# TensorE's four passes over the mixing stage: unrolled code turned into a loop on the engine

**Profiler page.** One profiled execution on the slowest core, in us unless ns is written; L12 is line 12 of the kernel. 1 busy time (PEld: TensorE's weight loads), 2 busy tenths in 40 slices (PEclk: granted clock), 3 DMA queues, 4 the chain that ended last, 5 costly groups with the idle time before them and its releaser, 6 DMA issues.

```text
span 1932.4 us, 35840 instructions
## 1 busy us (share of the span) xinstructions
PE 1901.5 (98%) x13774; PEld 1805.6 (93%) x13774; DVE 1099.8 (57%) x1287; ACT 897.5 (46%) x1159; POOL 74.9 (4%) x103
## 2 busy tenths in 40 slices
PE   6999999999999999999999998999999999999998
PEld 6999999999999999999999888999999999988886
DVE  5555555645655466444554556666666666755545
ACT  5444445444544455443434455454444554544443
POOL 4600000000000000000000000000000000000000
PEclk9999999999999999999999998999999999999999
DMA  6655655566555655565665754666666666565554
GB/s 206 197 174 165 181 172 172 174 175 175 170 179 170 177 166 180 170 191 190 185 191 190 256 177 142 182 183 181 183 184 183 179 182 183 182 214 190 192 189 141
DMA packets 166294, 351.35 MB, mean 182 GB/s; under 512 B 12916, under 2 KB 13517, under 8 KB 165581
## 3 DMA queue, kind: packets, MB, share of 16 engines
q1 hardware_dynamic: 165005, 344.40, 58.5%
q10 hardware_dynamic: 848, 4.79, 0.6%
q0 software_dynamic: 368, 1.09, 0.2%
HBM read 348.12 MB, written 2.12 MB: 181 GB/s over the span
## 4 chain that ended last, share of the span: by engine, by line
issue 59%; PE 39%; SPq 0%; POOLq 0%; DVE 0%; DMA 0%; ACT 0%; POOL 0%; DVEq 0%; ACTq 0%
PE ps L1112 12%; PE ps L1114 12%; PE ps L1113 12%; PE ps L1174 1%; PE ps L1247 1%; PE ps L1224 0%; PE ps L1182 0%; DMA raw<-in_w_in 0%; POOLq L446 0%; PE ps L1223 0%; SPq L387 0%; POOL stat L447 0%; SPq L389 0%; PE ps L1230 0%; SPq L381 0%
## 5 line engine op out<-in xcount | busy, mean ns | idle before, releaser
L813 DVE TENSOR_TENSOR w_lo<-raw,w_hi 128x1024 fp32r<-128x1024 f32 x638 | 781.9, 1229 | 721.4 <-ACT w_hi L517 718.3
L517 ACT ACTIVATE w_hi<-raw 128x1024 fp32r<-128x1024 f32 x640 | 676.3, 1059 | 841.7 <-PE ps L1114 681.8
L1112 PE MATMUL ps<-h_hi,w_hi 128*128 128x256 f32 x3200 | 908.3, 284 | 0.0
L1114 PE MATMUL ps<-h_hi,w_lo 128*128 128x256 f32 x3200 | 905.7, 283 | 0.0
L1113 PE MATMUL ps<-h_lo,w_hi 128*128 128x256 f32 x3200 | 905.7, 283 | 0.0
L1112 PEld LDWEIGHTS ps<-h_hi,w_hi 128*128 128x128 f32 x3200 | 614.5, 192 | 0.5
L1113 PEld LDWEIGHTS ps<-h_lo,w_hi 128*128 128x128 f32 x3200 | 614.5, 192 | 0.5
L1114 PEld LDWEIGHTS ps<-h_hi,w_lo 128*128 128x128 f32 x3200 | 614.3, 192 | 0.0
L1286 PE MATMUL ps<-w_hi,ks_hi 128*128 128x512 f32 x448 | 176.0, 393 | 0.2 <-DVE ks_lo L809 0.2
L1290 PE MATMUL ps<-w_lo,ks_hi 128*128 128x512 f32 x448 | 175.1, 391 | 0.0
L1286 PE MATMUL ps<-w_hi,ks_lo 128*128 128x512 f32 x448 | 138.7, 391 | 0.0
(11 more groups left out here) (166 smaller groups left out, 1381.0 us busy)
## 6 DMA issues: line engine op xcount, KB each, us to landing
raw<-in_w_in SPq DMA_DIRECT2D x288, 512.0 KB, 3.7
raw<-in_w_up SPq DMA_DIRECT2D x176, 512.0 KB, 4.1
raw<-in_w_down SPq DMA_DIRECT2D x88, 512.0 KB, 4.6
raw<-in_w_branch_m SPq DMA_DIRECT2D x32, 512.0 KB, 4.7
raw<-in_w_branch_a SPq DMA_DIRECT2D x32, 512.0 KB, 4.6
raw<-in_w_out SPq DMA_DIRECT2D x32, 512.0 KB, 3.8
x<-in_x ACTq DMA_DIRECT2D x1, 2048.0 KB, 11.6
gm<-in_x SPq DMA_DIRECT2D x3, 512.0 KB, 6.5
```

Source lines behind the costliest of these rows:

```text
L517: return nc.scalar.activation(out_ap, in_ap, ACT.Copy, scale=scale)
L813: nc.vector.tensor_tensor(w_lo[:, slot, :], raw[:, slot, :], w_hi[:, slot, :].bitcast(F32), ALU.subtract).then_inc(lo_done, 1)
L1112: nc.tensor.matmul(out_ap, stat_hi, mov_hi, start=start, stop=False, skip_group_check=True)
L1114: return nc.tensor.matmul(out_ap, stat_lo, mov_hi, start=False, stop=stop, skip_group_check=True)
```

**Starting point.**

- median of 3 runs: 1934.15 us (1934.03 to 1935.25)
- profiled execution, its own time: 1934.15 us
- its span: 1932.4 us
- TensorE matmul busy: 1901.5 us (98%)
- TensorE weight load busy: 1805.6 us (93%)
- VectorE busy: 1099.8 us (57%)
- ScalarE busy: 897.5 us (46%)
- granted TensorE clock, mean: 0.996 of full speed
- HBM read: 348.12 MB
- instructions: 35840

**Computes.**

```python
h = rmsnorm(x, g_pre_mix)
proj = h @ w_in
m_qk, m_v, m_o, m_if, a_q, a_k, a_v, merge = split(proj)
# branch M: causal convolution and silu of m_qk, chunkwise mLSTM over 8 heads,
#           head norm, times sigmoid(m_o), @ w_branch_m  -> y_m
# branch A: differential attention over 8 heads (ALiBi, block-causal),
#           head norm, @ w_branch_a                      -> y_a
g_m, g_a = split(sigmoid(merge))
mix = (g_m * y_m + g_a * y_a) @ w_out
x = x + rmsnorm(mix, g_post_mix)
h = rmsnorm(x, g_pre_ffn)
u = causal_dwconv(h @ w_up, width 3)
gate, val = split(u)
y = (gelu(gate) * val) @ w_down
x = x + rmsnorm(y, g_post_ffn)
```

**Patch.** TensorE's four passes over the mixing stage become a loop on the engine. The pass number `g` is then a register, so each count that depends on `g` is worked out in registers while the kernel runs, and the code of one pass is executed four times. The bodies of `ready`, `unit_channels` and `unit_tokens` are as before.

```diff
             last.then_inc(gates_psum, 1)
 
-            for g in range(TURNS_MIX):
+            with pe.Fori(0, TURNS_MIX) as g:
                 for u in range(U_MIX):
                     c = u // UNITS_CHUNK
                     if u % UNITS_CHUNK == 0:
```

**Forecast.** The prediction took TensorE to bound the kernel; with registers and jumps hidden behind queued matmuls, 1934.15 + 0 gave about 1934.5 us, within 1933 to 1943 us (faster 5%, within 0.2% 55%, slower 40%).

**After the run.** The edit cost 1.1% of the run time.

The changed kernel took 1956.44 us (median of 4 runs, 1954.53 to 1958.67) against 1934.7 us before (1934.03 to 1935.32): ratio 1.0108, interval 1.0094 to 1.0122, so the medians are 21.7 us apart. Three further executions of the changed kernel took 1954.32 to 1954.78 us. The forecast was 1934.5 us, no change.

A forecast was written before the change was run, and what follows sets the result against it.

The forecast's parts named there:

- TensorE bounds the kernel where the change acts: Mixing stage: TensorE is busy for all of each 194.5 us pass, at full clock; VectorE works 107 us, ScalarE 90.
- Register arithmetic for the waits costs nothing: Mixing stage: working out some twenty more wait values per pass in registers hides behind queued matmuls, 0 us.
- The jumps cost nothing, because the jumps of the branch and up-projection stages show no gap: Mixing loop: three taken jumps back cost 0 us, as in existing loops, whose 46.00 us turns run without a gap.
- The matmuls already issued may cover the fetch, wholly or in part: At the mixing loop's jumps: matmuls already queued may hide the fetch of code, wholly or partly; no size given.
- TensorE runs dry three times, 3 x 2.6 = 7.8 us, 11 us at most: Mixing loop: long body fetched again at each jump, 7.8 us slower, 1942 us, up to 11 us; slower given 40%.
- 58 packets are about what straight-line code of 13,774 pairs without repeats would need: Instruction queue, whole kernel before: its 0.95 MB in 58 packets taken as about the size of code without repeats.

**Why the prediction was wrong.**

The forecast was 1934.5 us, unchanged; the kernel took 1956.44 us, 21.7 us more than before.

The main cause: after each of the three jumps back TensorE stood still because the code of the long body was not at hand and had to be fetched again. Telling the sequencer at the top of each pass where the jump at its end would go, with nothing else changed, removed every stop in the mixing stage and brought the kernel from 1956.44 to 1938.2 us.

- **"TensorE bounds the kernel where the change acts": right.** What stopped it was paid in full. It was busy for all of a 194.7 us pass before; behind the first two jumps a pass took 201.7 us, and three such losses (7.0, 7.0 and 6.4 us in the profile) are the outcome.
- **"Register arithmetic for the waits costs nothing": right.** With the passes written out and the counts still in registers the kernel took 1933.97 us against 1934.87 us.
- **"The jumps cost nothing, because the jumps of the branch and up-projection stages show no gap": this is the step that failed.** It carried a price of 0 us from bodies of about 790 and 1,180 instructions over to one of about 2,920, where a jump cost 7.0 us. The branch stage itself shows that length decides: with its turn doubled to about 2,360 instructions, its one jump made a stop of 2.7 us and the kernel 4.3 us slower.
- **"The matmuls already issued may cover the fetch, wholly or in part": not wholly.** TensorE was still late by 2.83 us behind the first jump in the profile. Whether they covered a part stays open: no row shows how long a fetch takes from its request.
- **The rival, "TensorE runs dry three times, 3 x 2.6 = 7.8 us, 11 us at most", had the right cause and a third to a half of the size.** Its upper end, 1934 + 11 = 1945 us, lay outside the range given, 1933 to 1943 us. Two terms were missing. There were two stops for each jump, not one: at the first jump 2.83 us, then six matmuls, then 2.03 us. With the head of the loop placed at the start of a block of 256 instructions there was one stop for each jump, and the kernel took 1948.22 us; so in the changed kernel the head lay just ahead of the end of a block, and the block behind it had to be waited for as well. And the clock: the granted clock went from 1.00, which is 2.4 GHz, to 0.50, which is 1.2 GHz, behind the stop, and until it came back the matmuls started 0.21 us apart instead of 0.12. That cost 2.17 us at the first jump, nearly a third of its loss.
- **"58 packets are about what straight-line code of 13,774 pairs without repeats would need": misread.** The instruction queue moved 0.95 MB in 58 packets before, 16 KB each. The compiled program has about 14,900 instructions for TensorE, so a packet holds 256 of them, and 58 packets are the whole program once. Code of 13,774 pairs written out would be 27,548 instructions, or 108 packets. Read rightly, the row shows that the loops of the branch and up-projection stages ran on code that was kept. The changed program is only 25 blocks of 256 long and yet moved 66 packets: 25 once and 11.4 again for each of three jumps make 59, and the rest is about two blocks a jump, probably fetched ahead past the loop's end, which no run shows.

The Trainium skill, "Runtime: NRT & Kernel Launch", section "Instruction fetch mechanics", says that code is fetched in blocks of 16 KiB (256 instructions), that TensorE's instruction memory is 128 KiB (2,048 instructions), and that a taken jump whose target is not in the current window of two pages must wait until it is fetched. These runs agree on the block, 16 KB a packet, and bodies on either side of 2,048 instructions behaved differently: no stop at the jumps of about 790 and 1,180 instructions in the kernel before, stops at 2,360 and 2,920. Two blocks are only 512 instructions; for TensorE the jumps of the body of 1,180, which cost nothing, say otherwise, and the measurement decides. Against the 2,048 instructions of that page a body of 2,920 spoke for the stops, and 40% for a slower kernel was too low a chance.

What stays open: in the profiles the three jumps cost 20.5 us and the spans differ by 19.1. The start came 0.3 us earlier. Behind the second set of transposes the granted clock came back sooner (0.96 in the two microseconds in which the up projection begins, where it was 0.55 before), which gave back 0.8 us. The remaining 0.3 us are not explained. The fetch itself was seen only through the count of packets and the stops, not timed by a row of its own. And in the kernel with the hint one stop remained, 2.4 us at the up-projection's first jump, in a body of about 790 instructions; in the profile it and the clock behind it cost 4.0 us, the whole of the 3.3 us by which that kernel is slower than before. Why it came there, and in none of the other kernels, was not isolated. Short bodies were free at every jump but that one.

**What to carry to other kernels.**

Before writing a TensorE stage as a loop on the engine, count the instructions of its body, weight loads included: below about 1,200 the jump back was free here, with one exception of 4 us; from about 2,360 on it stopped TensorE for 3 to 5 us and then cost another 1.4 to 2.9 us at half clock. Between the two lengths nothing was measured. A price for a loop's jump can only be taken from a loop whose body is as long; compare the packets of the instruction queue with the length of the program to see which loops run on kept code. Where a long loop is wanted for its own sake, a hint of the jump at the top of the body took its stops away here (1956.44 to 1938.2 us), and placing the loop's head at the start of a block of 256 instructions took away the second of each pair (1948.22 us).

**What the runs showed of the hardware that had not been expected.**

- A stop of 2.8 us on TensorE was enough for the granted clock to be found at half speed when it went on, and it came back after 7 us (224.6 to 231.7 us), of which 2.0 us were a second stop (first jump). The Trainium skill, "TensorE: Matmul & The Clock Gate", section "What's actually happening", says that a clock gate sets the rate by how busy the array has been; the fall from 1.00 to 0.50 behind the stop agrees.
- With the loop's head at the start of a block, the matmuls behind the first jump's stop of 3.8 us started 0.12 us apart at first and 0.21 us apart only from 1.5 us after the restart; at the other two jumps they were slow from the restart. The lowered clock can begin in the middle of running matmuls.
- Removing the second stop of each pair did not win all of it: the first grew from 2.8 us to 3.8 us at the first jump. Either the two fetches had not been independent, or the time of a fetch varies; that profile is of the slowest of four executions (1946.04 to 1951.63 us), so these runs do not tell the two apart.
- The engine named behind a stop can be one that merely finished then: with the loop's head at the start of a block two stops of up to 3.7 us were put down to VectorE's split, and the third stood under "issue".
